# The low part of the up projection's weights: a transfer that adds the block to its negated high part, in place of a subtraction on VectorE

### What does this kernel compute?

```python
D_MODEL, D_FF, SEQ, DEC_SEQ = 1024, 2816, 128, 512      # 640 tokens in all
...
h2 = _modulate(_rmsnorm(x, p["norm2_g"]), shift2, scale2)
up = _dwconv3(h2 @ p["ffn_up"], p["ffn_conv"])           # (tokens, 2 * D_FF)
up_u, up_g = jnp.split(up, 2, axis=-1)
x = x + gate2[:, None, :] * ((jax.nn.silu(up_g) * up_u) @ p["ffn_down"])
```

### Which lines change?

In the up projection, from its third block on, the low part is no longer a VectorE subtraction. ScalarE writes the rounded block into the high buffer and the negated rounded block into the low buffer, from the same raw block. GpSimd then starts a transfer that reads the block once more from device memory and adds it onto the low buffer. TensorE waits for that transfer. SyncE reloads the raw buffer when ScalarE is done with it. The first two blocks, and all other stages, are as before.

```diff
 # SyncE
-        with sp.Fori(BLK_UP // 2 + 1, NBLK // 2) as i:
+        for s in range(2):
+            next_raw(BLK_UP + 2 + s)
+        with sp.Fori(BLK_UP // 2 + 2, NBLK // 2) as i:
             for s in range(2):
                 sp.wait_ge(hi_done, 2 * i + s - 1)
-                sp.wait_ge(lo_done, 2 * i + s - 1)
                 sp.dma_start(raw[s][:, :], wblk_d[2 * i + s]).then_inc(w_ld[s], 16)
         for s in range(2):
             sp.wait_ge(hi_done, NBLK - 1 + s)
-            sp.wait_ge(lo_done, NBLK - 1 + s)
             sp.dma_start(raw[s][:, 0:512], wdn_d[s]).then_inc(wd_ld[s], 16)
 # GpSimd
+        for i in range(BLK_UP // 2 + 1, NBLK // 2):
+            for s in range(2):
+                gp.wait_ge(hi_done, 2 * i + s + 1)
+                gp.dma_start(wlo[s][:, :], wblk_d[2 * i + s], accum_op=ALU.add).then_inc(lo_ld[s], 16)
 # TensorE
         with pe.Fori(1, FF // 2) as i:
             for s in range(2):
-                dense_block(2 * i + s + BLK_UP, s, h2hi, h2lo)
+                b = 2 * i + s + BLK_UP
+                pe.wait_ge(lo_ld[s], 16 * i)
+                for j in range(2):
+                    pe.wait_ge(tile_evac, 2 * b + j + 1)
+                    dense_tile(s, j, range(KD), h2hi, h2lo, out_halves(2 * j), 256).then_inc(tile_done, 1)
 # ScalarE, for blocks b + 2 in up_block, in place of next_hi
+        def next_parts(b, s):
+
+            ac.wait_ge(tile_done, 2 * b - 2)
+            ac.wait_ge(w_ld[s], 8 * (b - s) + 16)
+            ac.activation(whi[s][:, :], raw[s][:, :], ACT.Copy)
+            ac.activation(wlo[s][:, :], raw[s][:, :], ACT.Copy, scale=-1.0).then_inc(hi_done, 1)
 # VectorE, up_block
-            if split:
-                next_lo(b + 2, s)
```

More of the change, by code:

```diff
@@ L412, in build @@
     hi_done, lo_done = sem("weights_hi_split"), sem("weights_lo_split")
+    lo_ld = [sem(f"weights_lo_added{s}") for s in range(2)]
     tile_done, tile_evac = sem("product_tile_done"), sem("product_tile_read")
@@ L1520, in up_block @@
             if split:
-                next_hi(b + 2, s)
+                next_parts(b + 2, s)
             ac.wait_ge(conv_done, 2 * j0 + NU + 2)
@@ L2003, in _, with up_block @@
         next_lo(BLK_UP + 1, 1)
-        def up_block(b, j0, s, split):
+        def up_block(b, j0):
             for j, dst in ((0, fcu), (1, fcg)):
                 convolve(2 * b + j, j, lambda q, j=j: pc("fconv", 6 * j0 + 3 * j + q), fraw, facc, ((1, TP - 2, dst[:, :]),))
-            if split:
-                next_lo(b + 2, s)
             dv.wait_ge(tg_done, j0 + 1)
@@ L2014, in _ @@
         for j0 in range(2):
-            up_block(BLK_UP + j0, j0, j0 % 2, True)
+            up_block(BLK_UP + j0, j0)
         with dv.Fori(1, FF // 2 - 1) as i:
@@ L2018, in _ @@
             for s in range(2):
-                up_block(2 * i + s + BLK_UP, 2 * i + s, s, True)
+                up_block(2 * i + s + BLK_UP, 2 * i + s)
             st.leave(FF // 2 - 2)
@@ L2024, in down_lo @@
             TT(dlo[s][:, :], af[:, k, :], dhi[s][:, :].bitcast(F32), ALU.subtract).then_inc(d_lo, 1)
-        up_block(NBLK - 2, FF - 2, 0, False)
+        up_block(NBLK - 2, FF - 2)
         down_lo(0, 0, 0)
-        up_block(NBLK - 1, FF - 1, 1, False)
+        up_block(NBLK - 1, FF - 1)
         down_lo(1, 1, 1)
```

### Where does the old version spend its time?

The page is one execution under the profiler, slowest core; times in us unless marked ns, Lnnn a source line. Parts: engine busy times, 40 slices in busy tenths (PEclk is TensorE's granted clock), DMA queues, the critical chain, the costliest instruction groups (busy, mean ns, idle before and its releaser), DMA issues.

```text
span 1419.2 us, 31743 instructions
## 1 busy us (share of the span) xinstructions
PE 1299.3 (92%) x13903; PEld 1200.2 (85%) x13903; DVE 692.8 (49%) x1047; ACT 556.0 (39%) x861; POOL 45.3 (3%) x86
## 2 busy tenths in 40 slices
PE   4899999997999779799966989899999999899995
PEld 1899999997997554399946978799999999899995
DVE  3437633634454756465454531464545454534534
ACT  3645534422334576423342221553333333333433
POOL 0100020000010000000010000000000000000000
PEclk9999999999999979899987999999999999999998
DMA  9323374215000200200025387021212121022222
GB/s 392 125 69 108 125 281 141 97 47 194 8 5 3 89 1 0 77 27 4 4 75 218 128 347 262 30 90 60 89 59 88 59 85 41 15 73 73 69 74 89
DMA packets 25065, 135.63 MB, mean 96 GB/s; under 512 B 3040, under 2 KB 3808, under 8 KB 16384
## 3 DMA queue, kind: packets, MB, share of 16 engines
q1 hardware_dynamic: 19392, 104.64, 20.8%
q0 software_dynamic: 5568, 29.40, 5.4%
HBM read 113.72 MB, written 20.32 MB: 94 GB/s over the span
## 4 chain that ended last, share of the span: by engine, by line
PE 85%; DVE 5%; DMA 3%; ACT 3%; issue 2%; PEld 1%; POOLq 0%; SPq 0%; PEldq 0%; DVEq 0%; POOL 0%; ACTq 0%
PE ps L693 46%; PE ps L1167 11%; PE ps L863 4%; PE ps L851 3%; PE ps L831 2%; DMA adaw<-in_wada 2%; PE ps L1065 1%; PE ps L843 1%; PE ps L974 1%; DMA bld<-branch_scratch 1%; PE ps L718 1%; PE ps L728 1%; PEld ps L718 1%; PE ps L737 1%; PE ps L1041 1%
## 5 line engine op out<-in xcount | busy, mean ns | idle before, releaser
L693 PE MATMUL ps<-h2lo,whi 128*128 128x322 f32 x672 | 154.5, 311 | 0.7 <-ACT facc L1269 0.7
L693 PE MATMUL ps<-h2hi,wlo 128*128 128x322 f32 x672 | 155.0, 312 | 0.0
L693 PE MATMUL ps<-h2hi,whi 128*128 128x322 f32 x672 | 154.0, 310 | 0.0
L1591 DVE TENSOR_TENSOR wlo<-raw,whi 128x2048 fp32r<-128x2048 f32 x48 | 109.7, 2287 | 70.9 <-ACT whi L1230 70.9
L693 PE MATMUL ps<-hlo,whi 128*128 128x322 f32 x544 | 127.8, 316 | 1.0 <-ACT qkv L1295 1.0
L693 PE MATMUL ps<-hhi,wlo 128*128 128x322 f32 x544 | 125.4, 312 | 0.0
L693 PE MATMUL ps<-hhi,whi 128*128 128x322 f32 x544 | 124.7, 310 | 0.0
L693 PEld LDWEIGHTS ps<-h2hi,whi 128*128 128x128 f32 x672 | 114.2, 190 | 0.0
L693 PEld LDWEIGHTS ps<-h2lo,whi 128*128 128x128 f32 x672 | 113.0, 189 | 0.9 <-DVE wlo L1591 0.9
L693 PEld LDWEIGHTS ps<-h2hi,wlo 128*128 128x128 f32 x672 | 113.7, 189 | 0.0
L1638 DVE SCALAR_TENSOR_TENSOR facc<-fraw,par,facc 128x642 f32<-128x642 f32 x44 | 39.0, 887 | 138.5 <-ACT facc L1269 138.5
(11 more groups left out here) (331 smaller groups left out, 2606.6 us busy)
## 6 DMA issues: line engine op xcount, KB each, us to landing
raw<-in_wblk SPq DMA_DIRECT2D x48, 1024.0 KB, 4.9
adl<-in_wada SPq DMA_DIRECT2D x8, 2048.0 KB, 8.2
raw<-in_wdn SPq DMA_DIRECT2D x44, 256.0 KB, 2.6
adaw<-in_wada SPq DMA_DIRECT2D x4, 2048.0 KB, 20.5
gate_scratch<-gout POOLq DMA_DIRECT2D x16, 322.0 KB, 2.5
gld<-gate_scratch POOLq DMA_DIRECT2D x8, 644.0 KB, 4.2
attention_inputs_used<-attention_scratch SPq DMA_DIRECT2D x1, 5056.0 KB, 14.7
u_scratch<-uout POOLq DMA_DIRECT2D x12, 320.0 KB, 2.4
```

The costliest lines, as they stand in the source:

```text
L693: mm = pe.matmul(o, w, v, start=first, stop=last and w is hi and x is xh[n])
L1591: TT(wlo[s][:, :], raw[s][:, :], whi[s][:, :].bitcast(F32), ALU.subtract).then_inc(lo_done, 1)
```

### What were the times without the change?

| | before |
|---|---|
| median of 3 runs | 1419.72 us (1419.1 to 1420.06) |
| profiled execution, its own time | 1421.15 us |
| span of its trace | 1419.2 us |
| mean granted TensorE clock | 0.964 |
| TensorE matmul busy | 1299.3 us (92%) |
| VectorE busy | 692.8 us (49%) |
| ScalarE busy | 556.0 us (39%) |
| GpSimd busy | 45.3 us (3%) |
| low parts of 1 MB weight blocks, VectorE, whole kernel | 48 x 2287 ns, 109.7 us |
| high parts of the same, ScalarE | 48 x 1914 ns, 91.8 us |

### What was expected?

TensorE was taken to bound the up projection, so nothing could be gained; a 12.3 us transfer, 3.2 over the slack, in ten pairs adds 32 us to 1419.5, giving 1452 us, range 1419 to 1495.

### Did it help?

Run time went up by 1.6%.

| | before | after |
|---|---|---|
| median | 1419.89 us (1419.1 to 1424.19, 4 runs) | 1443.55 us (1440.71 to 1444.88, 4 runs) |
| ratio, after to before | | 1.0157, 95% interval 1.0141 to 1.0173 |
| profiled execution, span | 1419.2 us | 1440.9 us |
| VectorE busy | 692.8 us | 650.5 us |
| ScalarE busy | 556.0 us | 589.6 us |

A forecast was written before the change was run, and what follows sets the result against it.

The forecast's parts named there:

- Relieving VectorE gives nothing back: Up projection: TensorE is busy 272.00 of 272.00 us, so VectorE's 2.29 us a block leave a path that had room.
- ScalarE's added copy fits the room: Up-projection block: ScalarE also makes the negated copy, to 1037.7, with 9.1 us left until TensorE wants the block.
- 9.1 us of room for the transfer: Up-projection block: time from the end of ScalarE's negated copy, 1037.7, until TensorE wants the weight buffer, about 1046.8.
- The tanh: Up-projection block: the tanh was to come 1.9 us later, within VectorE's idle time.
- The addition alone, priced like a transfer of twice the size, 8.2 us: GpSimd's adding transfer: it reads block and destination, so it was estimated like a plain 2048 KB transfer, 8.2 us.
- that of a copy: Adding transfer: costs 4.9 us, about 9 beside the reload, inside the slack; time stays 1419.5 us; same had chance 0.24.
- three times that of a copy: Adding transfer: an addition at three times a copy's price gives near 19 us and some 1515 us; no separate chance given.
- The reload beside it adds its 4.9 us less 0.8, for 12.3 in all: Raw-buffer reload on the same DMA engines: 13.1 us together, less 0.8 for overlapping starts, 12.3, 3.2 over the slack.
- A late transfer is paid once in two blocks: Twenty up-projection blocks with two alternating buffers: an excess of 3.2 us counts in ten pairs, 32 us.

### Why was the prediction right, and which terms were off?

The main cause of the 24 us: the low part of a weight block now comes from an adding transfer that lands 10.8 us after its issue, because it runs beside the 1 MB reload of the raw buffer, started by the same signal. With 5.3 us before the issue and 0.1 after the landing this is 16.2 us from the readout that frees a buffer to its next use, where TensorE wants it after 14.0. Either half of that cause is enough to end the loss: with the reload held until the addition has landed, it lands in 7.9 us and the kernel takes 1422.61 us (ratio to before 1.0005, 0.9994 to 1.0017); with a copy in place of the addition (which leaves the low part wrong), beside the reload, it lands in 7.2 us and the kernel takes 1422.22 us (1.0008, 0.9997 to 1.0019).

Point by point:

- **Relieving VectorE gives nothing back.** Right. Its busy time fell from 692.8 to 650.5 us. With the reload held back all of this relief is there too and TensorE waits for a transfer once, for 0.3 us; the time is that of the kernel before within 0.2%. TensorE was busy without a gap in the stage, so there was nothing to win.
- **ScalarE's added copy fits the room.** Right. It lies on the path, 1.8 us of it, but the kernel with the reload held back has it too and is not slower. It counts only when the transfer behind it is late: with the negated copy written first the transfer starts 1.8 us earlier and the kernel takes 1421.6 us (1.0003, 0.9992 to 1.0015).
- **9.1 us of room for the transfer.** Too wide by 0.6. The prediction counted from one readout to the next, 14.3 us. TensorE begins a block 0.3 us before the readout of the last one and so wants the buffer after 14.0, and its first matmuls after a wait lose another 0.1. Less the 5.3 us from the readout to the issue and 0.1 from the landing to the first matmul this leaves 8.5. The tanh came 1.4 us later, not 1.9; VectorE waited for it, off the chain that sets the time.
- **The addition alone, priced like a transfer of twice the size, 8.2 us.** Right in size: 7.9 us alone, where a copy by the same queue takes 5.0. Beside it, the Trainium skill, "Collectives: The Full Stack", section "The bandwidth ceiling: the fold count and why AG ≠ RS ≠ AR", explains the slower reduce step by the two source reads that an add needs. The ratio here is 1.6 from issue to landing and 1.8 in busy time of the DMA engines (5.7 us for an addition, 3.2 for a copy); no run here tells the reads from the arithmetic. The two other prices that the prediction weighed, that of a copy and three times that of a copy, both fall.
- **The reload beside it adds its 4.9 us less 0.8, for 12.3 in all.** This is the term that was too large. It adds 2.9 us, for 10.8 in all. Of the reload's landing time only 3.1 us are work of the DMA engines, and of the addition's 7.9 only 5.7; the rest, about 2 us of each, is start and end, and two transfers begun together pay it once: the engines are at work for 9.1 of the 10.75 us until the addition lands. So nearly 2 us had to come off the sum, and not 0.8, a figure that the prediction worked out from no row. The landing times of plain transfers that it had read, 4.9 us for 1 MB and 8.2 for 2 MB, hold this already: 3.3 us for each MB and 1.6 that do not grow, which for three MB is 11.5. On how they are shared, the Trainium skill, "DMA: Bandwidth & Descriptors", section "Queues, rings and completion order", says that each engine takes turns between its queues, a packet at a time. The trace agrees so far that both transfers are slowed at once, the reload from 4.7 to 5.9 us while the addition goes from 7.9 to 10.8.
- **A late transfer is paid once in two blocks.** Right. 10.8 us of transfer less 8.5 of room is 2.3, times ten pairs 23 us; the span grew by 21.7 and the median by 23.7. In the changed kernel this is not one wait but two of about 0.9 us, one in each block, each with some 0.2 us for TensorE's restart. With 1.9 us more of ScalarE work ahead of every transfer (the negated copy made twice) TensorE has 10 waits in 20 blocks, 3.7 us each, and the wait per pair grows by the 1.9 once, not twice. The kernel then takes 1474.21 us, 30.7 more than the changed one. The longer waits are about 18 of this; most of the rest is the granted clock, which fell to 0.50 behind each wait and cost about 1.5 us a pair.

The forecast of 1452 us is 8 us over the measured 1443.55. The transfer was 1.5 us a pair too large (1.2 for the reload beside it, 0.3 for the addition), 15 us in ten pairs, and the room 0.6 us too wide, which took 6 of them off again. That the forecast came as near as 8 us is in part this luck: with the right room its transfer of 12.3 us would have given 38 us and 1458. With both terms as measured the sum is 23 us. The chances were 0.73 for slower and 0.24 for the same. The loss is clear of the noise, but at 1.6% it is small: whoever calls two times within 2% the same has to count it there, while the forecast, 2.3% over the kernel before, lies outside.

What stays open: why the waits even out over both blocks of a pair in the changed kernel, and how much of the 2.5 us by which an addition keeps the DMA engines busy longer than a copy is a second read. With the longer path only one block of a pair waits; it fits that the slow clock delays the end of that block by 1.5 us, by when the other buffer's transfer has landed, but no run tests it.

### What carries over to other kernels?

Before moving work from an engine that has room to the DMA engines, read the room of the buffer's round, from release through every step to next use, and price the transfer beside whatever the same signal starts. Count the room to the moment when the engine next starts on the buffer, and of two transfers begun together count the part that does not grow with their size once. Here an addition of 1 MB had 8.5 us, needed 7.9 alone and 10.8 beside a plain reload; holding back the reload, which lands some 21 us ahead of its use in the changed kernel, took the loss away. With two buffers in turn, an excess of the round over its room is paid once in two blocks, unless the waits grow long enough to cost TensorE its clock as well.

### What did the runs show of the hardware?

- An adding transfer of 1 MB from device memory into on-chip memory lands in 7.9 us by GpSimd's queue, a copy in 5.0. GpSimd is itself occupied longer by the issue, 0.86 us against 0.53.
- Between issue and landing the 16 DMA engines work 5.7 us for 1 MB added, 3.2 for 1 MB copied by GpSimd's queue and 3.1 by SyncE's; the other 2 us or so are start and end.
- Two 1 MB transfers slow each other, and a head start counts: begun together, the addition took 10.8 us and the reload 5.9; with the reload 1.8 us later, 9.2 and 8.7. Alone they take 7.9 and 4.7.
- Idle stretches of up to 1.4 us of TensorE left its granted clock at 1.00; after idle stretches of 3.7 us it was 0.50 for some 3.4 us of work, which cost about 1.5 us each. A path longer by 1.9 us a pair cost nearly twice that for this reason. The expectation of that run had left the clock out.
